# The last half tile of a down projection in two column parts

### What does this kernel compute?

```python
def _rmsnorm(x, w):
    xf = x.astype(jnp.float32)
    y = xf * lax.rsqrt(jnp.mean(xf * xf, axis=-1, keepdims=True) + EPS)
    return (y * w.astype(jnp.float32)).astype(x.dtype)

def _swiglu(hn, w_gate_up, w_down):
    gu = hn @ w_gate_up
    gate, up = jnp.split(gu, 2, axis=-1)
    return (jax.nn.silu(gate) * up) @ w_down

for l in range(DEPTH):                     # DEPTH = 2
    m, ... = _mixer(_rmsnorm(h, norm_mix_pre[l]), ...)
    h = h + _rmsnorm(m, norm_mix_post[l])
    f = _swiglu(_rmsnorm(h, norm_ffn_pre[l]), w_gate_up[l], w_down[l])
    h = h + _rmsnorm(f, norm_ffn_post[l])
```

### Which lines change?

The second half of the last tile of the last layer is computed in two parts of QC = 130 columns, one after the other, in two PSUM banks. Each part has its own copy, square, sum over partitions, Ln and Exp. The residual of part 0 is one multiplication and one addition over all 8 tiles; that of part 1 goes in two steps, 5 and 3 tiles. The stores follow these pieces.

```diff
+        QC = HC // 2
-        LAST = [(0, 4), (4, 7), (7, 8)]
-        Y_PARTS = [(0, 0, 4), (0, 4, 8)] + [(1, k0, k1) for k0, k1 in LAST]
+        LAST = [(0, 5), (5, 8)]
+        Y_PARTS = [(0, 0, 4, 0, HC), (0, 4, 8, 0, HC), (1, 0, KT, 0, QC)] + [(1, k0, k1, QC, HC) for k0, k1 in LAST]
...
+            def last_sum(l, part):
+                cols = slice(part * QC, (part + 1) * QC)
+                pe.wait_ge(s["sq_added"], nth_added(l, 3, KT - 2, 1))
+                pe.wait_ge(s["sq_ready"], nth_norm(l, 3) + HN + part)
+                mm(PS[:, 5, cols], ones, ss[:, 1, cols], start=True, stop=False)
+                mm(PS[:, 5, cols], ones, sqh[:, 1, 1, cols], start=False, stop=True).then_inc(s["norm_sum"], 1)
...
-                for a in range(2):
+                for a in range(2 if l + 1 < DEPTH else 1):
...
                 if l + 1 == DEPTH:
-                    norm_sum(l, 3, 1)
+                    for part in range(2):
+                        cols = slice(part * QC, (part + 1) * QC)
+                        if part:
+                            pe.wait_ge(s["half_free"], (l + 1) * SPLIT)
+                        for j in range(FT):
+                            b = i * FT + j
+                            ws = (l * SLABS + S_DN + b // 8) % NW
+                            for n, (w, x) in enumerate(((Wh, actH[:, j]), (Wh, act_low(j)), (Wl, actH[:, j]))):
+                                ins = mm(PS[:, 3 - part, cols], w[:, ws, b % 8, :], x[:, 1, cols], start=j == 0 and n == 0, stop=j == FT - 1 and n == 2)
+                            if j == FT - 1:
+                                ins.then_inc(s["tile_done" if part else "half_done"], 1)
+                            elif part and b % 8 == 7:
+                                ins.then_inc(s["slab_part"], 1)
+                            if part == 0 and j == 0:
+                                sum_added(l, 3, 0)
+                            if part == 0 and j == 4:
+                                norm_sum(l, 3, 0, True)
+                            if part and j == 8:
+                                last_sum(l, 0)
+                    last_sum(l, 1)
...
                     root_mean(3, 0)
-                    square_down(KT - 1)
-                    weigh(3, KT - 1, fT[:, KT - 1, 1], 1)
-                    root_mean(3, 1)
+                    for part in range(2):
+                        cols = slice(part * QC, (part + 1) * QC)
...
+                        A(sqh[:, 1, 1, cols], fT[:, KT - 1, 1, cols], ACT.Square).then_inc(s["sq_ready"], 1)
...
+                        A(fT[:, KT - 1, 1, cols], fT[:, KT - 1, 1, cols], ACT.Copy, scale=prm[:, l, row:row + 1]).then_inc(s["f_ready"], 1)
...
+                        step(A(rb[:, 1, cols], PS[:, 5, cols], ACT.Ln, scale=1.0 / D, bias=EPS))
+                        A(rb[:, 1, cols], rb[:, 1, cols], ACT.Exp, scale=-0.5).then_inc(s["rb_ready"], 1)
...
+                    if l + 1 == DEPTH and k0 == 1:
+                        dve.wait_ge(s["half_done"], (l + 1) * SPLIT + 1)
+                        V.tensor_copy(fT[:, KT - 1, 1, 0:QC], PS[:, 3, 0:QC]).then_inc(s["half_free"], 1)
...
+                    last_scaled(0, KT, 0)
+                    done(T_DN + KT - 1)
+                    freed(V.tensor_copy(fT[:, KT - 1, 1, QC:HC], PS[:, 2, QC:HC]), T_DN + KT - 1)
+                    last_added(0, KT, 0)
                     for k0, k1 in LAST:
-                        new_h(3, k0, k1, 1)
+                        last_scaled(k0, k1, 1)
+                        last_added(k0, k1, 1)
```

More of the change, by code:

```diff
@@ L570, in _ @@
                         slab(l * SLABS + n)
-            for a, k0, k1 in Y_PARTS:
-                sp.wait_ge(s["h_ready"], nth_norm(DEPTH - 1, 3) + a * KT + k1)
-                sp.dma_start(yT[:, k0:k1, a], hT[:, k0:k1, a]).then_inc(s["y_stored"], 16)
+            for a, k0, k1, c0, c1 in Y_PARTS:
+                sp.wait_ge(s["h_ready"], nth_norm(DEPTH - 1, 3) + (2 if c0 else a) * KT + k1)
+                sp.dma_start(yT[:, k0:k1, a, c0:c1], hT[:, k0:k1, a, c0:c1]).then_inc(s["y_stored"], 16)
             sp.wait_ge(s["tail_stored"], DEPTH * 16)
@@ L1858, in _ @@
                     root_mean(3, 0)
-                    square_down(KT - 1)
-                    weigh(3, KT - 1, fT[:, KT - 1, 1], 1)
-                    root_mean(3, 1)
+                    for part in range(2):
+                        cols = slice(part * QC, (part + 1) * QC)
+                        act.wait_ge(s["sq_added"], nth_added(l, 3, KT - 3, 1))
+                        if part:
+                            act.wait_ge(s["tile_free1"], (T0 + TILES) // 2)
+                        else:
+                            act.wait_ge(s["half_free"], (l + 1) * SPLIT + 1)
+                        A(sqh[:, 1, 1, cols], fT[:, KT - 1, 1, cols], ACT.Square).then_inc(s["sq_ready"], 1)
+                        act.wait_ge(s["sq_ready"], nth_norm(l, 3) + HN + part)
+                        row = R_FPOST + KT - 1
+                        A(fT[:, KT - 1, 1, cols], fT[:, KT - 1, 1, cols], ACT.Copy, scale=prm[:, l, row:row + 1]).then_inc(s["f_ready"], 1)
+                        act.wait_ge(s["norm_sum"], (l * 2 + 1) * 2 + 2 + part)
+                        step(A(rb[:, 1, cols], PS[:, 5, cols], ACT.Ln, scale=1.0 / D, bias=EPS))
+                        A(rb[:, 1, cols], rb[:, 1, cols], ACT.Exp, scale=-0.5).then_inc(s["rb_ready"], 1)
         @block.vector
@@ L2590, in _ @@
                             lo(G0 + SLABS + 1)
-                    if k0 == (2 if l + 1 < DEPTH else 4):
+                    if l + 1 < DEPTH and k0 == 2:
                         done(T_DN + KT - 1)
                         freed(V.tensor_copy(fT[:, KT - 1, 1], PS[:, 3, 0:HC]), T_DN + KT - 1)
+                    if l + 1 == DEPTH and k0 == 1:
+                        dve.wait_ge(s["half_done"], (l + 1) * SPLIT + 1)
+                        V.tensor_copy(fT[:, KT - 1, 1, 0:QC], PS[:, 3, 0:QC]).then_inc(s["half_free"], 1)
                 if l + 1 < DEPTH:
                     rest_x(0, KT - 1, 0, l + 1)
-                evacuated(T_DN + KT - 1)
+                    evacuated(T_DN + KT - 1)
                 if l + 1 < DEPTH:
@@ L2600, in _, with last_scaled, last_added @@
                 else:
+                    def last_scaled(k0, k1, part):
+                        cols = slice(part * QC, (part + 1) * QC)
+                        dve.wait_ge(s["rb_ready"], (l * 4 + 3) * 2 + 2 + part)
+                        dve.wait_ge(s["f_ready"], l * HN + HN + part)
+                        src = fT[:, k0:k1, 1, cols]
+                        step(V.tensor_tensor(src, src, rb[:, 1:2, cols].to_broadcast([P, k1 - k0, QC]), ALU.mult))
+                    def last_added(k0, k1, part):
+                        cols = slice(part * QC, (part + 1) * QC)
+                        to = hT[:, k0:k1, 1, cols]
+                        V.tensor_tensor(to, to, fT[:, k0:k1, 1, cols], ALU.add).then_inc(s["h_ready"], k1 - k0)
+                    last_scaled(0, KT, 0)
+                    done(T_DN + KT - 1)
+                    freed(V.tensor_copy(fT[:, KT - 1, 1, QC:HC], PS[:, 2, QC:HC]), T_DN + KT - 1)
+                    last_added(0, KT, 0)
                     for k0, k1 in LAST:
-                        new_h(3, k0, k1, 1)
+                        last_scaled(k0, k1, 1)
+                        last_added(k0, k1, 1)
 def _constants(nc_, heads, seq, nb, past_len=4096, rope_base=10000.0):
```

### Where does the old version spend its time?

How to read it: one execution, slowest core, us unless ns; L and a number is a source line. 1 busy time by engine, 2 the same in 40 slices (tenths; PEclk the granted TensorE clock), 3 DMA queues, 4 the chain that set the end, 5 groups by cost and what they waited for, 6 DMA issues and landing times.

```text
span 1382.4 us, 29088 instructions
## 1 busy us (share of the span) xinstructions
PE 1362.3 (99%) x12172; PEld 1339.7 (97%) x12172; DVE 1039.6 (75%) x1675; ACT 634.8 (46%) x1230; POOL 100.5 (7%) x141
## 2 busy tenths in 40 slices
PE   8999999999999999999999999999999999999997
PEld 8999999999999999999989999999999999999996
DVE  7746796768999898754586458968789989886545
ACT  5235554557545455422442364545575445454221
POOL 0001221000000000011000012110000000000110
PEclk9999999999999999999999999999999999999999
DMA  6332243122333333355413313321232333333552
GB/s 210 107 107 78 67 116 105 45 69 81 103 108 114 101 101 108 115 174 183 130 62 108 111 60 99 107 94 36 79 92 93 120 95 112 104 106 121 176 178 93
DMA packets 67491, 147.46 MB, mean 107 GB/s; under 512 B 20128, under 2 KB 23584, under 8 KB 67360
## 3 DMA queue, kind: packets, MB, share of 16 engines
q1 hardware_dynamic: 59536, 119.90, 27.3%
q0 software_dynamic: 7824, 25.70, 5.5%
HBM read 132.79 MB, written 12.78 MB: 105 GB/s over the span
## 4 chain that ended last, share of the span: by engine, by line
PE 88%; DVE 8%; ACT 1%; issue 1%; DMA 1%; SPq 0%; DVEq 0%; ACTq 0%
PE PS L676 48%; PE PS L1231 8%; PE PS L1232 8%; PE PS L1233 8%; PE PS L682 5%; DVE Wl L1875 1%; DVE hT L1913 1%; DVE Xl L1892 1%; DVE mT L1912 1%; PE PS L870 1%; DVE conv L2002 1%; PE PS L1197 1%; PE PS L1016 1%; PE PS L842 1%; PE PS L854 1%
## 5 line engine op out<-in xcount | busy, mean ns | idle before, releaser
L1310 ACT ACTIVATE Wh<-stage 128x1024 fp32r<-128x1024 f32 x143 | 151.1, 1058 | 327.6 <-PE PS L676 299.5
L676 PE MATMUL PS<-Xh,Wh 128*128 128x260 f32 x1376 | 285.5, 289 | 2.9 <-DVE Xl L1934 2.2
L676 PE MATMUL PS<-Xh,Wl 128*128 128x260 f32 x1376 | 277.0, 283 | 0.0
L676 PE MATMUL PS<-Xl,Wh 128*128 128x260 f32 x1376 | 276.5, 282 | 0.0
L1875 DVE TENSOR_TENSOR Wl<-stage,Wh 128x1024 fp32r<-128x1024 f32 x143 | 174.6, 1222 | 105.7 <-ACT Wh L1310 105.0
L676 PEld LDWEIGHTS PS<-Xh,Wh 128*128 128x128 f32 x1376 | 211.4, 189 | 6.5 <-DVE Xl L1934 2.6
L676 PEld LDWEIGHTS PS<-Xh,Wl 128*128 128x128 f32 x1376 | 211.8, 188 | 0.0
L676 PEld LDWEIGHTS PS<-Xl,Wh 128*128 128x128 f32 x1376 | 211.7, 188 | 0.0
L1231 PE MATMUL PS<-XU,hiA 128*128 128x260 f32 x448 | 126.8, 283 | 0.0
L1231 PE MATMUL PS<-XU,hiB 128*128 128x260 f32 x448 | 126.8, 283 | 0.0
L1232 PE MATMUL PS<-XU,hiB 128*128 128x260 f32 x448 | 126.6, 283 | 0.0
(11 more groups left out here) (384 smaller groups left out, 2865.8 us busy)
## 6 DMA issues: line engine op xcount, KB each, us to landing
stage<-w_slabs SPq DMA_DIRECT2D x143, 512.0 KB, 3.3
raw<-w_slabs SPq DMA_DIRECT2D x136, 256.0 KB, 3.0
dst<-state_ret POOLq DMA_DIRECT2D x32, 256.0 KB, 3.8
dst<-state_gdn POOLq DMA_DIRECT2D x32, 256.0 KB, 3.8
out_gdn_sample<-dst POOLq DMA_DIRECT2D x16, 256.0 KB, 3.0
out_ret_sample<-dst POOLq DMA_DIRECT2D x16, 256.0 KB, 3.5
hT<-x_t SPq DMA_DIRECT2D x3, 520.0 KB, 6.5
out_y_t<-hT SPq DMA_DIRECT2D x3, 520.0 KB, 3.0
```

Source lines behind the costliest of these rows:

```text
L676: ins = mm(pj(slot)[:, a], w[:, ws, pos, :], x[:, a, :], start=first and w is Wh and x is xh, stop=last and w is Wl)
L1310: A(Wh[:, G % NW], stage[:, G % NS], ACT.Copy).then_inc(s["hi_split"], 1)
```

### How long did it take before?

| what | value |
|---|---|
| median of 3 runs | 1385.88 us (1385.72 to 1387.19) |
| the profiled execution | 1384.18 us, span 1382.4 us |
| PE busy | 1362.3 us (99% of the span) |
| DVE busy | 1039.6 us (75%) |
| ACT busy | 634.8 us (46%) |
| share of PE in the chain that ended last | 88% |
| granted TensorE clock, mean | 0.998 |

### What did the forecast say?

The end was taken as bound by a chain: TensorE's last half tile, copy to root, VectorE residual, last store. Terms +7.6 - 0.6 - 2.5 + 0.3 to 0.7 gave about +5 us: 1391.0 us, range 1388.3 to 1397.0.

### Did it help?

The edit hardly moved the run time (+0.46%).

| | before | after |
|---|---|---|
| median | 1385.88 us (1385.57 to 1387.19, 5 runs) | 1391.89 us (1390.93 to 1393.29, 5 runs) |
| ratio | | 1.0046, 95% interval 1.0036 to 1.0057 |
| profiled execution, span | 1384.18 us, 1382.4 us | 1393.29 us, 1391.4 us |
| PE busy | 1362.3 us | 1370.7 us |
| TensorE matmul instructions | 12172 | 12242 |

The change costs 6.0 us. The two profiled spans differ by 9.0 us, but 2.7 us of that stand ahead of the changed code: the second half of the last tile begins at 1365.31 us after, and before at 1362.61 us (0.36 us, three products, ahead of the first sum in the earlier trace rows). Part of that comes from a stretch near the start, 12 to 20 us, where the mean granted clock was 0.79 after and 1.00 before (its two levels are 1.2 and 2.4 GHz); in the 4 us ahead of it TensorE had been busy for 1.44 us after and 2.53 us before.

The account below looks back on a forecast made before the run.

Parts of the forecast that it names:

- The pace: Second half of the last down-projection tile: a new 128x128 weight load starts every 0.113 us; 0.114 us taken per narrow product.
- TensorE's term: Last half tile's products cost 15.05 us instead of 7.9, early sum adds about 0.45 us; TensorE ends 7.6 us later.
- the extra sum: Early column sum of part one on TensorE: adds about 0.45 us, four passes at the weight-load pace.
- Residual on VectorE: Behind the last product: 1040 elements in two steps instead of 2080 in three, about 3.1 us instead of 5.6.
- Copy, square, sum and root: Behind the last product: copy, square, sum, Ln and Exp on half the columns, 2.2 us instead of 2.81.
- Stores: End of the kernel: stores stay near 2.6 us, perhaps 0.3 us more because three come close together.
- part one's residual hides under part two's products: Last half tile: the first part's VectorE residual work runs while TensorE computes the second part; no separate size given.
- Loads that hide fully: Last half tile: 130 columns take half the time of 260, half stays 7.9 us, kernel 1383.3 us; faster given 0.03.
- a narrow product at the pace of plain fp32: Last half tile: each narrow product takes 0.22 us, about +18 us in all; chance one in six.
- The four terms: Whole tail: TensorE +7.6, copy to root -0.6, residual -2.5, stores +0.3 to 0.7 us; about +5 us.

### Why was the prediction right?

The forecast was 1391.0 us, with a range of 1388.3 to 1397.0; 1391.89 us were measured, 6.0 us more than before. The main cause is the one it named: the last half tile is done in 132 products of 130 columns instead of 66 of 260, each loads a full 128x128 block of weights, and TensorE started these loads one every 0.111 us, hardly sooner than the 0.120 us that a product of twice the columns took.

- **The pace.** It was read ahead of the change from another place in the trace, where the full loads for products of only 16 columns started every 0.113 us; 0.114 us was taken. Measured: 0.111 us. Halving the columns therefore saved 8% of a product's time and not half. With the weight block cut to 64 columns, which leaves out half of the tile's rows, a product took 0.063 us and the kernel 1386.63 us. The Trainium skill, page "TensorE: Matmul & The Clock Gate", section "LDWEIGHTS (loading the stationary operand)", gives a load time of about P / 1.2 ns for P weight columns, by which a load is estimated at 107 ns for 128 columns and 53 ns for 64. The trace with 128 agrees within 4% (111 ns); the one with 64 lies 10 ns above, and as 63 ns is also about half of the 120 ns of a 260-column product, it doesn't test that figure. The Trainium skill, same page, section "Back-to-back issue gap", gives about 81 ns for a stream of load and matmul pairs at 128 columns; the measured 111 ns for this fp32r stream of 130 columns decides.
- **TensorE's term.** Forecast 7.6 us more up to the last product; measured 7.23 us (132 products at 0.110 us, the extra sum of 0.49 us, and 0.10 us more for the first half's two sums, against 66 products at 0.120). Splitting the products alone, with the rest of the kernel as before, gave 1391.78 us; putting them back alone, with the two-part tail kept, gave 1386.8 us. In that session the kernel before took 1384.7 us.
- **Residual on VectorE.** Forecast 2.5 us less, measured 2.67 us less. Half the elements are left behind the last product, in two steps instead of three.
- **Copy, square, sum and root.** Forecast 2.2 us instead of 2.81; measured 2.61. Two items ate most of the gain: the two ones-products of the sum now both wait for the square (0.46 and 0.24 us in the chain, where 0.72 us for one wide product stood), and 0.34 us pass between the end of part 1's copy and its square. Where that second item comes from was not tested.
- **Stores.** This term was mis-sized: 0.3 us more was forecast, 1.94 us measured. The step that failed is "part one's residual hides under part two's products". Only its multiplication did. Its addition stood in VectorE's order behind the copy of part 1, so its store left at about 1382.9 us, 1.5 us after the last product, while part 1's followed at about 1385.7 and 1386.9; the three overlapped and took 6.0, 4.6 and 4.0 us to land. With the addition placed ahead of the copy (one run, 1389.09 us), the last two landed in 2.7 and 2.3 us, and the tail from the last addition to the end was 2.84 us instead of 4.54.
- **The other sides.** Loads that hide fully, so that 130 columns take half the time of 260 (1383.3 us was worked out for that), did not occur. Nor did a narrow product at the pace of plain fp32 (0.22 us, about 18 us more in all). That pace was read from products of 260 columns: the extra sum, plain fp32 over 130 columns, took 0.49 us for four passes, about 0.12 us each, so the price itself did not fit narrow products.
- **The sum.** The four terms were forecast at 4.8 us together and are 6.3 us in the traces. The stores were 1.6 us too small and copy to root saved 0.4 us too little; TensorE's term was 0.4 us too large and the residual saved 0.2 us more. The time came nearer to the forecast (0.9 us) than these terms do (1.5 us) by chance: the medians lie 6.0 us apart and not 6.3, and the forecast of 5.1 us more lay above its own sum. The main term, though, was right by its working.

### What carries over to other kernels?

Before you split a matmul's moving columns to shorten a tail, look in the trace for the narrowest products with the same weight block: here the distance between their weight loads (0.113 us) foretold the pace of the split products (0.111 us), and the split bought the whole set of loads again. Splitting the work behind the products saved 2.9 us here, but the split of the products cost 7.2 us and the stores 1.9 us. What is meant to hide under a later product must also stand ahead, in the engine's order, of the instruction that waits for that product, down to the start of its store.

### What did the runs show of the hardware?

- At a granted clock of 1.00 the pace of fp32r products with 128x128 weights is almost flat from 130 to 260 columns (0.111 and 0.120 us); with 64 weight columns and 130 moving ones it is 0.063 us. The weight loads of 16-column products with plain fp32 operands and 128 weight columns started every 0.113 us.
- A store of 195 KB in rows of 520 bytes landed in 2.3 us with the store of part 0 sent 1.5 us sooner (counted from the last product; it had landed by then), and in 4.0 us where that store (520 KB, itself 6.0 us to land) was still on its way.
